# Moving projection units between the score blocks of a sparse-attention decoder layer

### What is the reference?

```python
h = rmsnorm(x); q, k, v, qi, wi, ki, za, u, vb, zb, ga, gb = split(h @ w_in)
s = relu(einsum('bthd,bsd->bths', qi, ki) * IDX_DIM ** -0.5)      # 16 indexer heads
score = einsum('bths,bth->bts', s, wi)                            # causal, then top 256
o_a = softmax(q @ k_sel * HEAD_DIM ** -0.5) @ v_sel
o_b = gelu(u) * (tril(W_s) @ layernorm(gelu(vb)) + b)
y_a = (o_a * silu(za)) @ w_proj_a;  y_b = (o_b * silu(zb)) @ w_proj_b
y = rmsnorm(x + (sigmoid(ga) * y_a + sigmoid(gb) * y_b) @ w_out)
```

### What does the change do?

`units` goes from [0, 2, 2, 2, 3, 3, 3, 2] to [0, 1, 1, 1, 2, 2, 3, 4]: 14 units beside scores, where it was 17. Two units (numbers 1 and 2) run alone after `idx_block(1)` and ahead of block 0's attention, in banks 0, 1 and 2, 3 instead of 5 and 6; that attention waits for the second one's eviction. The last eight units, where it was seven, run alone ahead of block 7's attention.

```diff
@@ -427,13 +427,18 @@
 
 
 
-    units = [0, 2, 2, 2, 3, 3, 3, 2]
-    tail_unit = sum(units)
+    units = [0, 1, 1, 1, 2, 2, 3, 4]
+    EARLY = 2
+    first_unit = [0] + [EARLY * (i > 1) + sum(units[:i]) for i in range(1, OWN)]
+    early_unit = sum(units[:2])
+    tail_unit = EARLY + sum(units)
 
     def unit_block(f):
         return (FM_U + f, FM_ZB + f - 8, FM_ZA + f - 16)[f // 8]
 
     def unit_banks(f):
+        if early_unit <= f < early_unit + EARLY:
+            return (0, 1) if (f - early_unit) % 2 == 0 else (2, 3)
         if f < tail_unit:
             return (5, 6)
         return (0, 1) if (f - tail_unit) % 2 == 0 else (2, 3)
@@ -446,7 +451,7 @@
 
 
 
-        first, n = 16 * sum(units[:i]), max(0, 18 * units[i] - 2)
+        first, n = 16 * first_unit[i], max(0, 18 * units[i] - 2)
         m0 = 4 if i >= 2 else 2
         span = 8 * (i + 1) - 2 - m0
         if not 0 <= m - m0 < span:
@@ -911,7 +916,7 @@
                 if f > tail_unit + 1:
                     pe.wait_ge(fill_act.sem, fill_act.at((f - 2, 1)))
             for hf in range(2):
-                if c == 0 and 1 <= f < tail_unit:
+                if c == 0 and 1 <= f < tail_unit and not early_unit <= f < early_unit + EARLY:
                     pe.wait_ge(fill_act.sem, fill_act.at((f - 1, hf)))
                 pe.matmul(ps[banks[hf]][:, 0:512], lhsT=w3[:, c, :], rhs=hT3[:, c, hf * 512:(hf + 1) * 512], start=(c == 0), stop=(c == 15))
             ins = pe.matmul(unit_col(f), lhsT=w3[:, c, :], rhs=hsT[:, c:c + 1], start=(c == 0), stop=(c == 15))
@@ -981,6 +986,9 @@
             tok = slice(i * 128, (i + 1) * 128)
             if t >= 3:
                 pe.wait_ge(att_act.sem, att_act.at(n - 3))
+            if t == 0 and i == 0:
+
+                pe.wait_ge(fill_act.sem, fill_act.at((early_unit + EARLY - 1, 1)))
             if t == 0 and i == OWN - 1:
 
                 pe.wait_ge(fill_act.sem, fill_act.at((23, 1)))
@@ -996,7 +1004,7 @@
             if kb == 0 and i >= 1:
                 pe.wait_ge(att_dve.sem, att_dve.at((i - 1, g, "c")))
             if kb == 0 and g == 0:
-                f = sum(units[:i + 2]) if i + 1 < OWN else 24
+                f = EARLY + sum(units[:i + 2]) if i + 1 < OWN else 24
                 pe.wait_ge(fill_act.sem, fill_act.at((f - 1, 1)))
             for u in range(4):
 
@@ -1028,6 +1036,9 @@
                     pe.wait_ge(smp_dve.sem, smp_dve.at("oaTs"))
                 idx_block(i + 1)
                 pe.wait_ge(idx_act.sem, idx_act.at(last_pair[i]))
+                if i == 0:
+                    for s in range(16 * early_unit, 16 * (early_unit + EARLY)):
+                        fill_step(s)
             else:
                 for s in range(16 * tail_unit, 16 * 24):
                     if s == 16 * (tail_unit + 1):
@@ -1288,7 +1299,7 @@
         def idx_block(i):
             if units[i]:
 
-                act.activation(out=tbl[:, 8 + i:9 + i], in_=epsc[:, 0:1], func=unit_func(sum(units[:i])))
+                act.activation(out=tbl[:, 8 + i:9 + i], in_=epsc[:, 0:1], func=unit_func(first_unit[i]))
             half = None
             for kg in range(i + 1):
                 for j in range(8):
@@ -1310,14 +1321,18 @@
         for i in range(OWN):
             if i + 1 < OWN:
                 idx_block(i + 1)
+                if i == 0:
+                    for f in range(early_unit, early_unit + EARLY):
+                        unit_out(f, 0)
+                        unit_out(f, 1)
             else:
 
                 act.wait_ge(proj_pe.sem, proj_pe.at(NF + tail_unit - 1))
                 act.wait_ge(att_dve.sem, att_dve.at((i - 1, 1, "n")))
                 act.activation(out=sm[:, 32:40], in_=ps[7][:, 300:308], func=AF.Gelu).then_inc(gm_act.sem, gm_act.up("uTs"))
-                act.activation(out=sm[:, 40:48], in_=ps[7][:, 308:316], func=AF.Silu)
+                act.activation(out=sm[:, 40:48], in_=ps[7][:, 308:316], func=AF.Silu).then_inc(gm_act.sem, gm_act.up("z7"))
                 nz = tail_unit - 16
-                act.activation(out=sm[:, 24:24 + nz], in_=ps[7][:, 316:316 + nz], func=AF.Silu).then_inc(gm_act.sem, gm_act.up("z7"))
+                assert nz == 0
                 for f in range(tail_unit, 24):
                     unit_out(f, 0)
                     unit_out(f, 1)
```

### What does the profiler show before the change?

One profiled execution on the slowest core, in us unless ns is written; L12 is line 12 of the kernel. 1 busy time (PEld: TensorE's weight loads), 2 busy tenths in 40 slices (PEclk: granted clock), 3 DMA queues, 4 the chain that ended last, 5 costly groups with the idle time before them and its releaser, 6 DMA issues.

```text
span 1671.0 us, 29708 instructions; the slowest of 8 cores (1658.9 to 1671.0 us)
## 1 busy us (share of the span) xinstructions
PE 1535.6 (92%) x10786; PEld 755.1 (45%) x10786; DVE 866.4 (52%) x1472; ACT 765.3 (46%) x1160; POOL 157.2 (9%) x313
## 2 busy tenths in 40 slices
PE   4999998999988798898989889899899999999997
PEld 2666644444433343434435245454444444444443
DVE  3877710015778678586877979606611111111334
ACT  3766622100166787888989994373211101111112
POOL 1223221000010000000000000101011111100000
PEclk9999999999988999999999999999999999999999
DMA  8888536543213121112020112943156664343343
GB/s 204 277 252 257 162 68 98 89 72 53 40 33 64 20 39 20 39 20 39 10 46 5 20 20 42 167 128 88 23 104 127 124 117 83 66 74 57 152 160 118
DMA packets 41534, 149.30 MB, mean 89 GB/s; under 512 B 5657, under 2 KB 6188, under 8 KB 35119
## 3 DMA queue, kind: packets, MB, share of 16 engines
q0 software_dynamic: 28032, 89.68, 28.7%
q1 hardware_dynamic: 13362, 57.72, 10.6%
HBM read 192.97 MB, written 25.18 MB: 131 GB/s over the span
## 4 chain that ended last, share of the span: by engine, by line
PE 77%; DVE 7%; ACT 7%; issue 4%; DMA 3%; POOL 0%; DVEq 0%; ACTq 0%; POOLq 0%
PE psall L841 23%; PE psall L916 7%; PE psall L881 7%; PE psall L1121 7%; PE psall L705 7%; PE psall L1134 6%; DVE arena L1711 4%; PE psall L1061 3%; ACT arena L1249 3%; PE psall L987 3%; PE psall L1004 3%; PE psall L988 3%; PE psall L897 3%; ACT arena L1266 2%; DMA arena<-pool_ki,arena 2%
## 5 line engine op out<-in xcount | busy, mean ns | idle before, releaser
L841 PE MATMUL psall<-arena 128*128 128x512 bf16 x1824 | 444.8, 380 | 1.7 <-DVE arena L1485 1.2
L1711 DVE TENSOR_SCALAR_CACHE_REDUCE arena<-arena 128x512 uint8<-128x512 f32 (+7 forms) x128 | 334.3, 2611 | 14.2
L1249 ACT ACTIVATE arena<-psall 128x1024 bf16<-128x1024 f32 x288 | 284.1, 1026 | 57.6 <-PE psall L881 56.3
L916 PE MATMUL psall<-arena 128*128 128x512 bf16 x768 | 208.0, 384 | 1.9 <-ACT arena L1274 1.9
L881 PE MATMUL psall<-arena 128*128 128x512 bf16 x576 | 178.8, 396 | 29.9 <-ACT arena L1249 27.6
L1858 DVE TENSOR_TENSOR arena<-psall,arena 128x512 f32<-128x512 f32 x64 | 41.2, 686 | 280.8 <-PE psall L1122 280.8
L1266 ACT ACTIVATE arena<-psall 128x512 bf16<-128x512 f32 x288 | 169.5, 597 | 25.6 <-PE psall L988 9.3
L1354 ACT ACTIVATE arena<-psall 128x512 f32<-128x512 f32 x32 | 19.2, 599 | 304.9 <-PE psall L848 304.9
L841 PEld LDWEIGHTS psall<-arena 128*128 128x128 bf16 x1824 | 115.4, 97 | 94.5 <-issue 3.6
L705 PE MATMUL psall<-arena 128*128 128x512 bf16 x512 | 144.8, 383 | 10.7 <-ACT arena L1188 7.3
L848 PE MATMUL psall<-arena 128*128 128x1 bf16 x891 | 147.7, 166 | 0.0
(11 more groups left out here) (301 smaller groups left out, 1736.6 us busy)
## 6 DMA issues: line engine op xcount, KB each, us to landing
arena<-x_all SPq DMA_DIRECT2D x40, 1024.0 KB, 7.4
arena<-wfm POOLq DMA_DIRECT2D x80, 512.0 KB, 6.1
arena<-wout POOLq DMA_DIRECT2D x16, 512.0 KB, 6.7
y_own<-arena POOLq DMA_DIRECT2D x8, 1024.0 KB, 4.4
spill<-arena SPq DMA_DIRECT2D x24, 256.0 KB, 4.9
arena<-spill SPq DMA_DIRECT2D x3, 2048.0 KB, 17.6
knew<-arena POOLq DMA_DIRECT2D x32, 128.0 KB, 4.5
vnew<-arena POOLq DMA_DIRECT2D x32, 128.0 KB, 5.9
```

What stands on the lines that cost most here:

```text
L841: pe.matmul(ps[pa + hf][:, 0:512], lhsT=w3[:, c, :], rhs=hT3[:, c, hf * 512:(hf + 1) * 512], start=(c == 0), stop=(c == 15))
L916: pe.matmul(ps[banks[hf]][:, 0:512], lhsT=w3[:, c, :], rhs=hT3[:, c, hf * 512:(hf + 1) * 512], start=(c == 0), stop=(c == 15))
L1249: act.activation(out=Rb[n % 4], in_=psall[:, pa * 512:(pa + 2) * 512], func=AF.Relu).then_inc(idx_act.sem, idx_act.up(n))
L1711: v = done(dve.tensor_scalar(out=jnk3[:, 0:span], in0=accs[i % 2][:, 0:span], scalar1=TC[:, k:k + 1], scalar2=None, op0=ALU.is_ge, op1=ALU ...
```

### How fast was the old version?

| | before |
|---|---|
| time, median of 3 runs | 1671.88 us (1671.25 to 1798.8) |
| span of the profiled execution | 1671.0 us, slowest of 8 cores (1658.9 to 1671.0) |
| TensorE matmul busy | 1535.6 us, 92% |
| VectorE busy | 866.4 us, 52% |
| ScalarE busy | 765.3 us, 46% |
| mean granted TensorE clock, core 7 | 0.974 |
| block 0's mask, block 7's mask | start at 494.7 and 1072.9 us |

### Faster or slower?

Run time went down by 0.6%.

| | before | after |
|---|---|---|
| time, median | 1672.49 us (4 runs: 1671.25, 1671.88, 1673.1 and 1798.8) | 1662.76 us (4 runs, 1661.13 to 1663.66) |
| ratio | | 0.994, 95% interval 0.9928 to 0.9952 |
| span of the profiled execution | 1671.0 us | 1661.0 us, slowest of 8 cores (1647.5 to 1661.0) |
| TensorE, VectorE, ScalarE busy | 1535.6, 866.4, 765.3 us | 1531.8, 866.9, 762.6 us |

The change makes the kernel faster by 0.5 to 0.6%: 9.7 us by the medians of the table, 9.1 us against 1671.88 us, the median of the runs before without the one at 1798.8 us. That is beyond the measurement's uncertainty.

What follows compares the result with a forecast made beforehand. With TensorE's work unchanged, the prediction summed its idle time between about 490 and 1080 us, where three engines hand one another work: 4 + 8 + 5 us gained, 11 lost, 6 to 7 off, giving 1665 us, range 1656 to 1674.

Steps and rivals of the forecast that it cites:

- 4 us gained around block 0's attention: Around block 0's attention, early units put 7.2 us of work ahead of TensorE's hole; later attention and normalisation leave 4 us gained.
- 8 hidden in block 7: Block 7's scores, ScalarE the limit: two more units (14.4 us) fill about 8 us of idle time, lengthening the stage by 5.
- 5 in the tail: Tail: the eighth unit fills the 5.3 us wait for the last mask and costs 2 us more.
- 11 lost in blocks 2 to 5: Blocks 2 to 5 lose 29 us of TensorE work but shorten by 18, at ScalarE's pace, leaving 11 us new idle.
- the forecast's rate: Blocks 2 to 5: 29 us of TensorE work taken away shortens them by an estimated 18 us.

### Why was the prediction right, and which of its steps missed?

The forecast was 1665 us, 6 to 7 us faster, range 1656 to 1674. Measured were 1662.76 us, 9.7 us under the median before (1672.49) and 9.1 under the median of the three runs before that agree (1671.88). Range and direction held. Of its four terms (4 us gained around block 0's attention, 8 hidden in block 7, 5 in the tail, 11 lost in blocks 2 to 5) the tail's held as put, and three were mis-sized, partly against one another; that the sum came out so near is in part luck.

The main cause of the gain: TensorE's work stayed the same and less of the stretch was lost around it, because the units went to places that hide more of them. The stages are cut at ScalarE's table loads, and each is the mean of the eight cores in one execution. From block 1's scores to the end of block 7's attention that mean fell from 661.5 to 652.3 us. The front (scores of blocks 1 and 2, attentions of 0 and 1) fell by 5.0 us with no work taken away. The scores of blocks 3 to 5 fell by 17.9 us for three units, 21.6 us of matmuls, block 7's scores rose by 9.9 us for two units, 14.4 us, the tail by 1.8 us for one unit, 7.2 us, and block 6's scores with the attentions of blocks 2 to 6 by 2.0. Each part also pays alone: the kernel with only the front part (one unit fewer beside the scores of blocks 1 and 2, two units alone ahead of block 0's attention) took 1666.6 us against 1671.2, that with only the late part (one unit fewer in each of blocks 3 to 5, two more in block 7, one more in the tail) 1663.4 against 1670.5. That the destination sets the price was shown by moving one and the same unit out of block 5, which gave back 6.5 us each time: into the tail it cost 1.8 us (1667.2 us in all), into block 7 4.8 (1668.3), into block 6 9.0 (1674.4, slower than the 1671.2 before). By time the tail and block 7 are not told apart, block 6 is. A higher granted clock has a share in the gain: its mean over the cores went from 0.977 to 0.979, an estimated 3 of the 9 us, and no run separates it.

**The tail: as predicted.** The eighth unit alone ahead of block 7's attention was to fill the 5.3 us wait for the last mask and cost 2 us more. The wait is gone from the trace, and the tail with block 7's attention grew by 1.8 us. This held because both sides could be read: ten bisection steps of 5.2 us, and seven units that ended 5.3 us ahead of them.

**The front: gain too small, and only half of the reason.** I counted 4 us gained of the 7.2 that a third unit ahead of block 0's attention costs, all from work put into the hole there, and a rate of 18 us for 29 for the unit that block 2 loses. Together that would have been 1.3 us off the front; 5.0 were measured, and against the other kernels with the old front, which took 98.7 to 99.5 us there where the one before took 97.6, it would be 6 to 7. These rows of the waits of the kernel before, 500 to 562 us, and after, 506 to 560 us, show the hole closing (L1738, after L1753, is VectorE's normalisation of an attention output; L897, after L902, the sum over heads; L1012, after L1020, the transposes of an attention output; L1004, after L1012, the attention's second matmul; L1266, after L1277, the exponential; who waited, for whom, us in total, times, longest):

```profile
PE psall L1004 <- ACT arena L1266: 3.5, 3, 1.5
PE psall L1012 <- DVE arena L1738: 3.1, 1, 3.1
PE psall L897 <- DVE arena L1738: 2.0, 1, 2.0
```

```profile
PE psall L962 <- DVE arena L1741: 1.9, 1, 1.9
...
PE psall L1012 <- ACT arena L1277: 1.5, 2, 0.9
PE psall L902 <- DVE arena L1753: 1.2, 1, 1.2
PE psall L1020 <- DVE arena L1753: 1.1, 1, 1.1
```

TensorE's wait for VectorE's normalisations fell from 5.1 to 2.3 us, but a new one of 1.9 us came, for block 1's mask (L1741), ahead of the sample's matmuls (L962) and block 1's attention. What I did not see is that the lone unit seems to be cheaper in itself. With one lone unit instead of two, and so with as much work ahead of block 0's attention as before, the kernel took 1660.7 us where the late part alone took 1663.4. Those executions overlap, but block 1's scores with their second unit took 31.5 to 32.6 us on the eight cores, where every core with both units between the scores took 32.8 to 35.9. At a like granted clock of 0.95 that is still 1 us, at 0.90 2 to 3. Two units beside 16 score pairs share two banks, and the second waited 1.9 us for the first's eviction; the lone one has banks of its own and runs behind the scores, and which of the two pays was not tried apart. So in a small block the place that a unit leaves has a price too.

**Blocks 2 to 5: the step that failed.** I took it that lighter blocks fall back to ScalarE's pace, so that 29 us of matmuls would give back only 18 us and leave 11 us of new idle time. Block 2's part cannot be told from the front's. Blocks 3, 4 and 5 gave back 5.0, 7.7 and 5.3 us by the mean of the cores, 17.9 for 21.6 us of matmuls, where the forecast's rate gives 13.4. These are their scores on the profiled cores, before and after, at nearly the same granted clocks (us, busy times of TensorE's matmuls, its weight loads, VectorE, ScalarE and GpSimd, granted clock):

```profile
562.34:611.36 49.02, 39.57 (x245) 15.27 (x243) 36.82 (x66) 36.97 (x42) 1.09 (x2) 0.93 0.11 20
628.47:690.77 62.30, 53.02 (x316) 20.11 (x315) 42.02 (x62) 47.51 (x54) 1.61 (x3) 0.93 0.18 33
714.22:778.64 64.42, 57.17 (x350) 21.53 (x349) 46.75 (x58) 54.09 (x63) 1.61 (x3) 0.97 0.15 27
```

```profile
558.42:602.35 43.93, 33.42 (x197) 11.55 (x197) 36.73 (x70) 35.25 (x41) 0.56 (x1) 0.92 0.03 4
619.57:672.60 53.03, 44.55 (x269) 16.46 (x268) 43.00 (x62) 44.38 (x51) 1.08 (x2) 0.93 0.11 18
695.22:754.08 58.86, 50.78 (x302) 17.58 (x301) 46.74 (x58) 53.63 (x61) 1.08 (x2) 0.97 0.11 20
```

TensorE's busy time fell by 21.0 us and its idle time rose only from 26.0 to 27.1. Its wait for ReLUs from 480 to 1140 us shrank from 25.6 to 23.1 us instead of growing. ScalarE was not at its limit: even after the change it is busy 35.25 of block 3's 43.93 us and 44.38 of block 4's 53.03; only block 5, with 53.63 of 58.86, comes near it. Of the rest, the largest piece is not its doing at all. The next rows are TensorE's waits in block 3's scores, before (563 to 611 us) and after (559 to 602 us); L881, after L886, is the score matmul and L1249, after L1260, the ReLU:

```profile
PE psall L897 <- DVE arena L1738: 4.8, 1, 4.8
PE psall L881 <- ACT arena L1249: 2.8, 4, 1.1
PE psall L897 <- ACT arena L1249: 1.8, 1, 1.8
```

```profile
PE psall L902 <- DVE arena L1753: 4.9, 1, 4.9
PE psall L886 <- ACT arena L1260: 2.5, 6, 0.9
PE psall L902 <- ACT arena L1260: 1.8, 1, 1.8
PE psall L1020 <- DVE arena L1753: 1.1, 1, 1.1
```

The first sum over heads waits for VectorE's normalisation, and the last for the last ReLU. Neither changed with the number of units (4.8 and 4.9, 1.8 and 1.8 us), and they would have been in a price per block. Between blocks 4 and 5 a table load moved too: ScalarE switches from gelu to silu at unit 8, which was in block 4 and is in block 5 now, 1.28 us each time. In the block that has it, TensorE's last sum waits 3.1 us for the last ReLU instead of 1.8. Without it the two would give back 6.4 and 6.6 us, close to a unit's 7.2. The Trainium skill, "ScalarE: Activation LUTs", section "What ACT_TABLE_LOAD costs", has about 1283 ns for such a load, and the trace agrees with its 1.28 us.

**Block 7: hidden 4 to 4.5 us, not 8.** I read 3.1 to 3.3 us idle of every 20 as room. (The forecast also said that the stage would lengthen by 5 us; 14.4 us less the 8 of its sum is 6.4.) The mean of the cores lengthened by 9.9 us. The stage of block 7's scores on a core before and a core after that were both granted 1.00, with the columns as above:

```profile
897.90:969.40 71.50, 61.52 (x365) 20.35 (x365) 59.25 (x55) 68.32 (x78) 1.08 (x2) 1.00 0.07 12
```

```profile
886.40:968.40 82.00, 73.53 (x461) 28.05 (x461) 59.27 (x55) 71.28 (x83) 2.16 (x4) 1.00 0.17 31
```

The stage grew by 10.5 us. The idle time hardly fell (9.98 to 8.47 us), and 96 more matmuls, 14.4 us of them when they run alone, added 12.0 us of recorded busy time. With two units ScalarE is busy 68.32 of 71.50 us, near its limit; with four it is busy 71.28 of 82.00 while TensorE is busy 73.53. That fits what the single unit moved here cost, about 4 us at a like clock, against some 6 for the one after it: the room is used up by the first. The gaps that stayed are at the block's start, at its last sum and after each unit's end. The Trainium skill, "Perfetto Trace Analysis", section "Identifying the Most-Contended Engine", says that matmul busy time is not a good measure of how near TensorE is to its roofline, the most that it could do; the trace agrees in so far as 14.4 us of matmuls added 12.0 us of busy time.

So the front with blocks 2 to 5 came out 8 us better than forecast (22.9 us off instead of 14.8), block 7 3.5 us worse (9.9 more instead of 6.4), and block 6 with the attentions between, put at nothing, 2 us worse. The misses had opposite signs, which is why the sum was only some 3 us off; nothing in the forecast's reasoning made them cancel.

### What carries over to other kernels?

When work of fixed size is moved between stages that share engines, price each stage with and without it from the trace, and do not assume that the lighter stage falls to the other engine's busy time: look first whether that engine was ever at its limit there, and take the waits that stand at a block's ends as a constant. Compare stages on cores of a like granted clock: block 7's scores with the same two units took 71.6 us at 1.00 and 73.0 at 0.98. The best places for filler are the waits for an engine that runs a fixed serial chain, as here the ten bisection steps ahead of the last mask. Where two pieces of filler follow each other in the same banks, look for the second one's wait for the first one's eviction (1.9 us here); banks of its own for it were not tried alone.

### What did the runs show that I had not expected?

- The same unit costs 1.8, 4.8 or 9.0 us by where it runs (1.8, about 4 and 8.4 at a like granted clock), and a fourth unit beside block 6's 56 score pairs costs more than the 7.2 us that it takes alone; why is open.
- Block 7's third unit cost about 4 us and the third and fourth together 10.5: what the first of them finds free, the second does not.
- Two units and 16 score pairs took 32.8 us and more with both units between the scores, and 31.5 to 32.6 with the second unit behind them.
